# Beginnings and ends of the runs of seven products reordered, and two of four weight sums of a block formed by accumulating transfers

## The diff under test

Block sums 1 and 3 are no longer VectorE subtractions: ScalarE writes the negated block into quad_v (`weight_negated`), and GpSimd issues a transfer from SBUF to SBUF that adds the other block to it (`weight_added`, 256 KB each, 64 transfers in all). SyncE's reloads, ScalarE's roundings of kinds 5 and 7 and VectorE's sum 2 and low part 3 wait for them. In the last block of a run TensorE takes the order 5, 6, 2, 7, 3, 4. The first block of a run has all its weight kinds but 4 rounded ahead of the run, and the last plain group's work is placed elsewhere: VectorE finishes it before the first block's first sum, and ScalarE and VectorE form its silu early and its low parts (`plain_low(2)`) behind the first block's copies. Two blocks wait for the plain group's products where buffers are shared. Apart from the blocks, the cross-attention of both layers shares one set of semaphores (counts offset by `before`), and one rotation (`qk_rotated(0)`) stands two gate heads later in VectorE's order.

```diff
 
-def counts(lead, window):
+def counts(lead, window, last=None):
 
     table, value = {}, 0
     for l in (0, 1):
         for c in (0, 1):
             order = [(0, i) for i in lead]
             for n in range(QUADS[c]):
-                order += [(n + later, i) for later, i in window if n + later < QUADS[c]]
+                in_order = last if last and n + 1 == QUADS[c] else window
+                order += [(n + later, i) for later, i in in_order if n + later < QUADS[c] and (n + later, i) not in order]
...
-DONE = counts((1,), ((0, 5), (0, 2), (0, 6), (0, 3), (0, 7), (1, 1), (0, 4)))
-SUMMED = counts((1, 2, 4, 3), ((1, 1), (1, 2), (1, 4), (1, 3)))
-HIGH = counts((1, 5, 2, 6), ((0, 3), (1, 1), (0, 7), (0, 4), (1, 5), (1, 2), (1, 6)))
-LOW = counts((1, 5, 2), ((0, 6), (1, 1), (0, 3), (0, 7), (0, 4), (1, 5), (1, 2)))
+DONE = counts((1,), ((0, 5), (0, 2), (0, 6), (0, 3), (0, 7), (1, 1), (0, 4)), ((0, 5), (0, 6), (0, 2), (0, 7), (0, 3), (0, 4)))
+SUMMED = counts((2, 4), ((1, 2), (1, 4)))
+HIGH = counts((1, 5, 2, 6, 3, 7), ((0, 3), (1, 1), (0, 7), (0, 4), (1, 5), (1, 2), (1, 6)))
+LOW = counts((1, 5, 2, 6, 3, 7), ((0, 6), (1, 1), (0, 3), (0, 7), (0, 4), (1, 5), (1, 2)))
...
                         elif half == 0:
                             sp.wait_ge(s_p, DONE[q - 2, 1])
-                            sp.wait_ge(s_v, SUMMED[q - 2, 3])
+                            sp.wait_ge(s_added[1], 16 * (q - 1))
+                            sp.wait_ge(s_neg, 2 * (q - 1))
                         else:
                             sp.wait_ge(s_p, DONE[q - 2, 3])
+                            sp.wait_ge(s_added[3], 16 * (q - 1))
...
+            def weight_added(l, c):
+
+                for n in range(QUADS[c]):
+                    q = QUAD0[l, c] + n
+                    for i, other in ((1, quad_block(q, 1, 2)), (3, quad_block(q, 2, 2))):
+                        pool.wait_ge(s_neg, 2 * q + (1 if i == 1 else 2))
+                        if i == 3:
+                            pool.wait_ge(s_qraw[2 * (q % 2) + 1], 32 * (q // 2 + 1))
+                        if q:
+                            pool.wait_ge(s_added[i], 16 * q)
+                        pool.dma_start(quad_v[:, q % 2, i - 1], other, accum_op=ALU.add).then_inc(s_added[i], 16)
...
                     high(at_unit, UNIT0[f"down{l}{c}"])
+                    weight_added(l, c)
...
                     quad_product(l, q, 5, d, True)
-                    quad_product(l, q, 2, b, True)
-                    pe.wait_ge(s_cp, COPIED[q, "c1"])
-                    quad_product(l, q, 6, a, False)
-                    pe.wait_ge(s_cp, COPIED[q, "c5"])
-                    quad_product(l, q, 3, d, False)
-                    pe.wait_ge(s_cp, COPIED[q, "u2"])
-                    quad_product(l, q, 7, a, False)
                     if n + 1 < n_quads:
+                        quad_product(l, q, 2, b, True)
+                        pe.wait_ge(s_cp, COPIED[q, "c1"])
+                        quad_product(l, q, 6, a, False)
+                        pe.wait_ge(s_cp, COPIED[q, "c5"])
+                        quad_product(l, q, 3, d, False)
+                        pe.wait_ge(s_cp, COPIED[q, "u2"])
+                        quad_product(l, q, 7, a, False)
                         first_product(n + 1)
+                    else:
+                        pe.wait_ge(s_cp, COPIED[q, "c1"])
+                        quad_product(l, q, 6, a, False)
+                        quad_product(l, q, 2, b, True)
+                        pe.wait_ge(s_cp, COPIED[q, "u2"])
+                        quad_product(l, q, 7, a, False)
+                        pe.wait_ge(s_cp, COPIED[q, "c5"])
+                        quad_product(l, q, 3, d, False)
                     pe.wait_ge(s_cp, COPIED[q, "u3"])
                     quad_product(l, q, 4, a, False)
...
                     if q >= 2:
                         dve.wait_ge(s_p, DONE[q - 2, (5, 6, 7, 4)[i - 1]])
-                    if i == 1:
-                        dve.wait_ge(s_qraw[2 * (q % 2)], 32 * (q // 2 + 1))
-                        x, y = quad_block(q, 1, 2), quad_block(q, 1, 1)
-                    elif i == 2:
+                    if i == 2:
                         dve.wait_ge(s_qraw[2 * (q % 2) + 1], 32 * (q // 2 + 1))
-                        dve.wait_ge(s_v, SUMMED[q, 1])
+                        dve.wait_ge(s_added[1], 16 * (q + 1))
                         x, y = quad_block(q, 2, 2), quad_v[:, q % 2, 0]
-                    elif i == 3:
-                        x, y = quad_block(q, 2, 2), quad_block(q, 1, 2)
                     else:
                         dve.wait_ge(s_v, SUMMED[q, 2])
                         x, y = quad_block(q, 2, 1), quad_v[:, q % 2, 1]
...
                 def weight_low(q, i):
 
                     dve.wait_ge(s_wh, HIGH[q, i])
+                    if i == 3:
+                        dve.wait_ge(s_added[3], 16 * (q + 1))
                     dve.tensor_tensor(kind_lo(q, i), kind_full(q, i), kind_hi(i).bitcast(F32), ALU.subtract).then_inc(s_wl, 1)
 
                 def quad_begin(q):
 
-                    weight_sum(q, 1)
                     weight_low(q, 1)
                     weight_sum(q, 2)
                     weight_sum(q, 4)
-                    weight_sum(q, 3)
                     weight_low(q, 5)
                     weight_low(q, 2)
-
-                def quads(c, rest):
+                    weight_low(q, 6)
+                    weight_low(q, 3)
+                    weight_low(q, 7)
+
+                def quads(c, rest, later):
...
-                        weight_low(q, 6)
+                        if n:
+                            weight_low(q, 6)
+                        if n == 0:
+                            rest()
                         if more:
-                            weight_sum(q + 1, 1)
                             weight_low(q + 1, 1)
-                        weight_low(q, 3)
                         if n:
+                            weight_low(q, 3)
                             free(n - 1)
                         if n and not up:
                             f_low(n - 1, 0)
-                        if n == 0:
-                            rest()
+                        if c == 0 and n == 0:
+                            dve.wait_ge(s_ff_prod, 2 * PLAIN * (l + 1))
+                        if c == 0 and n == 1:
+                            dve.wait_ge(s_ff_lo, 2 * PAIRS0[l, 0])
                         dve.wait_ge(s_p, DONE[q, 2])
                         dve.wait_ge(s_cp, COPIED[q, "c1"])
                         dve.tensor_tensor(ff[:, 0, 0:QHALF], home(n, 1), copied["c1"][:], ALU.add).then_inc(s_c, 1)
                         if more:
                             weight_sum(q + 1, 2)
-                        weight_low(q, 7)
+                        if n:
+                            weight_low(q, 7)
                         if more:
                             weight_sum(q + 1, 4)
-                            weight_sum(q + 1, 3)
                         weight_low(q, 4)
                         dve.wait_ge(s_p, DONE[q, 3])
                         dve.wait_ge(s_cp, COPIED[q, "u2"])
...
                             low_to(down0 + 1)
                         dve.wait_ge(s_cp, COPIED[q, "u3"])
                         dve.tensor_tensor(ff[:, 1, QHALF:], copied["u3"][:], copied["c5"][:], ALU.add).then_inc(s_c, 1)
+                        if n == 0:
+                            later()
                         if up:
                             r = q // 2
                             dve.wait_ge(s_c, 3 * q + 3)
...
                     plain_gate(2)
                     plain_up(2)
                     plain_product(2)
-                    plain_low(2)
-
-                quads(0, rest_of_plain)
+
+                quads(0, rest_of_plain, lambda: plain_low(2))
...
+                    elif i in (5, 7):
+                        act.wait_ge(s_added[{5: 1, 7: 3}[i]], 16 * (q + 1))
                     else:
-                        act.wait_ge(s_v, SUMMED[q, {5: 1, 6: 2, 7: 3, 4: 4}[i]])
+                        act.wait_ge(s_v, SUMMED[q, {6: 2, 4: 4}[i]])
                     act.activation(kind_hi(i), kind_full(q, i), ACT.Copy).then_inc(s_wh, 1)
 
-                def quads(c, rest):
+                def weight_negated(c, n, i):
+
+                    q = QUAD0[l, c] + n
+                    if q >= 2:
+                        act.wait_ge(s_p, DONE[q - 2, {1: 5, 3: 7}[i]])
+                    act.wait_ge(s_qraw[2 * (q % 2)], 32 * (q // 2 + 1))
+                    act.activation(quad_v[:, q % 2, i - 1], quad_block(q, 1, {1: 1, 3: 2}[i]), ACT.Copy,
+                                   scale=-1.0).then_inc(s_neg, 1)
...
                             silu(q - 1, home(n - 1, 0), 2)
-                        weight_high(c, n, 3)
+                        if more:
+                            weight_negated(c, n + 1, 1)
+                            weight_negated(c, n + 1, 3)
```

(83 more changed lines are left out.)

## The program it belongs to

```python
def swiglu(h, w_gate_up, w_down):
    gate, up = jnp.split(h @ w_gate_up, 2, axis=-1)
    return (jax.nn.silu(gate) * up) @ w_down
...
for layer in range(DEPTH):
    ...
    h = h + swiglu(rms_norm(h, ffn_norm[layer]), ffn_w_gate_up[layer], ffn_w_down[layer])
```

## Where the time went without the edit

| | before |
|---|---|
| median of three runs | 1315.07 us |
| the profiled execution: time | 1315.03 us |
| its span | 1313.2 us |
| granted clock of TensorE, mean | 0.996 |
| PE busy | 1293.2 us (98%) |
| DVE busy | 919.2 us (70%) |
| ACT busy | 532.5 us (41%) |
| POOL busy | 262.0 us (20%) |
| DMA, mean | 100 GB/s |

### One profiled run, no edit

How to read it: one execution, slowest core, us unless ns; L and a number is a source line. 1 busy time by engine, 2 the same in 40 slices (tenths; PEclk the granted TensorE clock), 3 DMA queues, 4 the chain that set the end, 5 groups by cost and what they waited for, 6 DMA issues and landing times. The chain is left out here.

```text
span 1313.2 us, 20022 instructions
## 1 busy us (share of the span) xinstructions
PE 1293.2 (98%) x7566; PEld 1120.6 (85%) x7566; DVE 919.2 (70%) x1458; ACT 532.5 (41%) x1124; POOL 262.0 (20%) x294
## 2 busy tenths in 40 slices
PE   9999999999999899999999999999999899999998
PEld 7878778888888898899988878888888898899986
DVE  8996856346689784378945778566789873489842
ACT  5247356114533461056622347425423650066512
POOL 2212154312322002100021126313221002000020
PEclk9999999999999999999999999999999899999999
DMA  6333323232433332333333341133333332343232
GB/s 229 105 105 104 98 65 97 79 98 81 128 90 103 94 100 91 98 117 97 89 105 112 104 117 56 53 100 95 99 91 99 93 103 91 96 129 98 82 96 96
DMA packets 96685, 130.73 MB, mean 100 GB/s; under 512 B 5296, under 2 KB 61872, under 8 KB 96592
## 3 DMA queue, kind: packets, MB, share of 16 engines
q1 hardware_dynamic: 94960, 127.42, 31.7%
q10 hardware_dynamic: 1632, 2.05, 0.6%
HBM read 124.67 MB, written 2.10 MB: 97 GB/s over the span
## 5 line engine op out<-in xcount | busy, mean ns | idle before, releaser
L703 POOL TENSOR_SCALAR w_hi<-raw 128x1024 fp32r<-128x1024 f32 x162 | 189.9, 1173 | 952.1 <-PE ps L908 379.9
L1413 DVE TENSOR_TENSOR w_lo<-raw,w_hi 128x1024 fp32r<-128x1024 f32 x161 | 201.7, 1257 | 181.4 <-POOL w_hi L703 178.8
L776 PE MATMUL ps<-f_hi,w_hi 128*128 128x512 f32 x720 | 281.3, 391 | 1.2 <-ACTq L2356 0.9
L780 PE MATMUL ps<-f_hi,w_lo 128*128 128x512 f32 x720 | 280.3, 389 | 0.0
L779 PE MATMUL ps<-f_lo,w_hi 128*128 128x512 f32 x720 | 280.3, 389 | 0.0
L906 PE MATMUL ps<-zq_hi,quad_hi 128*128 128x256 f32 x896 | 256.0, 286 | 9.7 <-ACT copied_u L2594 9.7
L907 PE MATMUL ps<-zq_lo,quad_hi 128*128 128x256 f32 x896 | 255.2, 285 | 0.0
L906 PEld LDWEIGHTS ps<-zq_hi,quad_hi 128*128 128x128 f32 x896 | 173.7, 194 | 11.1 <-ACT copied_u L2594 10.9
L907 PEld LDWEIGHTS ps<-zq_lo,quad_hi 128*128 128x128 f32 x896 | 173.7, 194 | 0.2
L776 PEld LDWEIGHTS ps<-f_hi,w_hi 128*128 128x128 f32 x720 | 135.1, 188 | 30.3 <-ACTq L2356 1.3
L780 PEld LDWEIGHTS ps<-f_hi,w_lo 128*128 128x128 f32 x720 | 135.2, 188 | 28.3
(11 more groups left out here) (259 smaller groups left out, 2030.4 us busy)
## 6 DMA issues: line engine op xcount, KB each, us to landing
quad_raw<-in_w_gate_up SPq DMA_DIRECT2D x64, 512.0 KB
raw<-in_w_down SPq DMA_DIRECT2D x44, 512.0 KB
raw<-in_w_gate_up SPq DMA_DIRECT2D x48, 256.0 KB
raw<-in_w_in SPq DMA_DIRECT2D x20, 512.0 KB
raw<-in_w_out SPq DMA_DIRECT2D x20, 512.0 KB
raw<-in_xa_wkv SPq DMA_DIRECT2D x16, 512.0 KB
raw<-in_w_in SPq DMA_DIRECT2D x16, 256.0 KB
raw<-in_xa_wq SPq DMA_DIRECT2D x8, 512.0 KB
```

The source lines that it names most:

```text
L703: pool.tensor_scalar(w_hi[:, slot], raw[:, slot], 1.0, 1.0, ALU.mult, ALU.mult).then_inc(s_hi, 1)
L776: ins = pe.matmul(o, whi, rhi, start=start, stop=False)
L780: return pe.matmul(o, wlo, rhi, start=False, stop=stop)
L1413: dve.tensor_tensor(w_lo[:, slot], raw[:, slot], w_hi[:, slot].bitcast(F32), ALU.subtract).then_inc(s_lo, 1)
```

## A guess before measuring

TensorE was taken as the bound in the runs of seven products, with late adds on its path. 1315 - 8 (reordering) + 31 (late adds) = 1338 us, range 1305 to 1385 us.

## Measured

Slower: a run takes 3.3% more time than it did.

The kernel after the change took 1358.63 us (median of four runs, 1356.07 to 1361.24) against 1315.1 us before, a ratio of 1.0333 with a 95% interval of 1.0321 to 1.0346: slower by 43.5 us.

The account below looks back on a forecast made before the run.

Parts of the forecast that it names:

- TensorE bounds, and freeing VectorE buys nothing: In the runs of seven products TensorE is the bound; VectorE losing two sums of 0.68 us a block gains nothing.
- The add must land some 3.3 us after the negation, will take 4 to 5 us, and delays each block by 1.1 us: In 28 blocks, ScalarE's rounding of kind 5 waits for the add, holding up copy u2 and product 7 about 1.1 us.
- VectorE is caught by the same landing: In blocks that prepare a next one, VectorE's second sum waits for the same add's landing; no separate size given.
- 28 blocks x 1.1 us = 31 us: The add's delay recurs in each of the 28 blocks that prepare a next one, costing 31 us in all.
- The reordering takes back 8 of 9.7 us: In runs' first and last blocks, new end order and moved plain group recover about 8 of 9.7 us of waits.
- The way to the other side, adds that land within 3.3 us: Adds land in time in the blocks, leaving only the 8 us gain: 1307 us; chance of faster 0.29.

## Afterwards

### Why the prediction was right in its direction and low in its size

The kernel became slower, 1358.6 us, within the range 1305 to 1385 us and 20.6 us above the 1338 us that were named as likeliest. The main cause is that 28 of the 32 blocks hold TensorE up until an adding transfer has landed: with the two sums back on VectorE and the reordering kept the kernel took 1313.9 us, 44.7 us less. Point by point:

- **TensorE bounds, and freeing VectorE buys nothing.** Right. VectorE lost 32 us of busy time (919.2 to 887.1 us) and the kernel got slower.
- **The add must land some 3.3 us after the negation, will take 4 to 5 us, and delays each block by 1.1 us.** Right. From the issue to the landing it took 4.2 us in a block of the last run, and the 24 waits inside the runs are 0.90 us and about 1.27 us in turn. They recur since the negation stands behind the silu that opens the block. With the first negation moved about 5 us up, all 64 adds kept, these waits vanished and the time was 1323.6 us, so lateness is the cause and not the traffic. VectorE is caught by the same landing, as was said: with ScalarE's copy moved ahead of the wait the kernel still took 1349.0 us, and two blocks inside a run took 22.8 us, as they had.
- **28 blocks x 1.1 us = 31 us.** This term was mis-sized; it measured 44.7 us. The first blocks of the four runs wait 2.3 to 4.4 us instead of 1.1 us (12.1 us in sum, where 4.4 us were counted), because the add comes later there: one was issued at 573.30 us and its data used at 580.80 us, while the loads of the next weights kept the DMA engines busy (share 0.90 from 572 to 576 us). That the loads delay it was not tried alone; with plain copies these four waits were still 1.4 to 2.1 us. And each wait costs 0.25 us more than its idle time, 7 us in all; that was not counted.

```profile
573.30 1.28 POOL L732 DMA_DIRECT2D quad_v<-quad_raw  x1 [6.22 <-ACT quad_v L2617]
```

```profile
580.80 0.63 ACT L2609 ACTIVATE quad_hi<-quad_v 128x512 fp32r<-128x512 f32 x1 [5.95 <-DMA quad_v<-quad_raw]
```

- **The reordering takes back 8 of 9.7 us.** This step failed. Reordering alone, with the sums on VectorE, gave 1313.9 us against 1314.5 us for the kernel before, a ratio of 0.9997 (0.9987 to 1.0007). Its two halves cancel. The new beginnings remove two waits of 3.9 us, and with them stretches at the lower clock: with the sums on VectorE, the old product order at the ends and the new beginnings the kernel took 1302.1 us, 12.7 us less than before. Some 2 us of that lie ahead of the runs, whose first product started at 434.1 us in the profile before and at 431.8 to 432.6 us in the seven profiles with the change or parts of it; the prediction put nothing there, and which part of the change it is was not tried alone. The new product order at the ends removes four waits of 0.47 us and makes four of 1.95 us, since VectorE forms low part 7 behind its wait for product 2, which now ends later; with that one subtraction moved ahead of the wait, the new order kept and the sums on VectorE, the kernel took 1300.5 us. The prediction looked at the copies that TensorE waited for and not at what the new order asks of VectorE.
- **The way to the other side, adds that land within 3.3 us.** With plain copies in place of the adds, landing in 2.7 us where a block waits for them (3.0 us in the median), the same kernel took 1323.0 us. So an add as fast as that would have brought the waits inside the runs nearly to nothing, but not the 1307 us: 15.1 us of waits stay in the first blocks and at the ends.

The Trainium skill, "DMA: Bandwidth & Descriptors", section "Anatomy of one DMA — SWDGE (gpsimd) path", gives 2.0 us plus the bytes at 436 GB/s for one transfer from GpSimd; an estimate from it for 256 KB is 2.6 us. The plain copies, 2.7 us at the least and 3.0 us in the median, bear it out; the adds, 4.2 us at the least and 5.5 us in the median, do not. The section "SWDGE vs HWDGE vs iDMA" of the same page says that a packet holds preferably up to 4096 bytes; the plain copies agree (3.3 KB a packet in the mean), the adds went in packets of 0.5 KB.

### What to carry to other kernels

Before work is moved from an engine with time to spare to a transfer, take the instant at which its result is used and count back: engine order fixes when the source is ready, so a transfer that is late by 1 us is late in every block. A wait that the profile puts down to one engine may have a second engine 0.1 us behind it at the same source; here moving the named one alone won nothing inside the runs, and starting the source earlier took these waits away. When the order of products is changed, go through every engine's program for the parts that stand behind a wait for a product that now comes later.

### What the runs showed of the hardware

Some waits of TensorE cost more than they last, since its clock falls behind them. The profiles of before and after behind their longest waits (stretch, length, busy us of PE, PEld, DVE, ACT and POOL, granted clock, DMA share, GB/s), before first:

```profile
1024.00:1028.00 4.00, 1.12 (x5) 1.13 (x6) 4.00 (x8) 3.65 (x8) 0.00 (x0) 0.63 0.53 135
1028.00:1032.00 4.00, 4.00 (x21) 4.00 (x21) 3.70 (x7) 1.01 (x2) 0.00 (x0) 0.51 0.00 0
1032.00:1036.00 4.00, 4.00 (x35) 4.00 (x35) 0.86 (x2) 2.68 (x7) 0.00 (x0) 1.00 0.42 131
```

```profile
580.00:584.00 4.00, 1.73 (x8) 1.73 (x9) 3.05 (x6) 2.24 (x5) 0.00 (x0) 0.71 0.37 117
584.00:588.00 4.00, 4.00 (x21) 4.00 (x21) 1.50 (x3) 1.21 (x3) 0.00 (x0) 0.50 0.00 0
588.00:592.00 4.00, 4.00 (x33) 4.00 (x33) 0.00 (x0) 2.57 (x7) 1.20 (x2) 0.94 0.44 133
```

TensorE was never idle from 584 to 588 us and yet ran 21 matmuls where some 35 go at full speed: it stood at 1.2 instead of 2.4 GHz. In the profiled runs such stretches stand behind both waits of 3.9 us of the kernel before, behind some of the waits of 1.95 us (one of four with the sums on VectorE), behind the waits of 4.4 and 3.0 us of the kernel after, and behind none of its 24 waits of 0.9 to 1.4 us. All four runs of the kernel with the old order at the ends show a mean clock of 0.999 or 1.000, and that fits the 11.8 us that came from undoing waits of 5.9 us.

An add by a transfer from GpSimd took 4.2 us to landing where a copy of the same 256 KB took 2.7 us (the shortest of 64; in the median, which counts the overlapping second transfer of each block, 5.5 and 3.0 us). It went in 6.6 times the packets and cost 0.54 us more of GpSimd's time for each issue.

Low part 7 at the ends of the runs also ran longer than elsewhere. With the sums on VectorE it started at 489.24 us, while a rounding of the next stage's weights ran on GpSimd, and took 1.42 us; elsewhere it takes 0.68 us:

```profile
489.08 1.05 POOL L705 TENSOR_SCALAR w_hi<-raw 128x1024 fp32r<-128x1024 f32 x1 [1.83 <-PE ps L922]
```

At the end of the last run of the kernel after, low part 7 (the first of the two subtractions in the line of VectorE below) started 0.15 us ahead of the rounding:

```profile
1290.93 2.13 DVE L2055 TENSOR_TENSOR quad_v_lo<-quad_v,quad_hi 128x512 fp32r<-128x512 f32 x2
```

```profile
1291.08 1.43 POOL L707 TENSOR_SCALAR w_hi<-raw 128x1024 fp32r<-128x1024 f32 x1 [2.14 <-PE ps L925]
```

```profile
1291.76 0.35 PE L923 MATMUL ps<-zq_hi,quad_hi 128*128 128x256 f32 x1 [1.21 <-DVE quad_v_lo L2055]
```

There it took 0.68 us, and TensorE waited 1.21 instead of 1.95 us. The rounding took 1.43 instead of 1.04 us, and the subtraction behind it 1.53 us. In all eight ends of these two profiles the subtraction that started while the rounding ran was the slow one, so by this comparison 0.74 us of each wait of 1.95 us came from the meeting. No run took the rounding away to try it.
